# A hybrid decoder layer on eight cores: small product groups wait for their bank when the program is built, and the sample recurrence is spread between the convolution's products

**Trace summary.** How to read it: one execution, slowest core, us unless ns; L and a number is a source line. 1 busy time by engine, 2 the same in 40 slices (tenths; PEclk the granted TensorE clock), 3 DMA queues, 4 the chain that set the end, 5 groups by cost and what they waited for, 6 DMA issues and landing times.

```text
span 1617.3 us, 28059 instructions; the slowest of 8 cores (1605.1 to 1617.3 us)
## 1 busy us (share of the span) xinstructions
PE 1520.7 (94%) x9411; PEld 1477.4 (91%) x9411; DVE 731.6 (45%) x1433; ACT 720.7 (45%) x1427; POOL 268.5 (17%) x512
## 2 busy tenths in 40 slices
PE   6999989899998999999899999899998989999996
PEld 5999989899997999988899999899988988989985
DVE  3441356644326843055654413774225664433146
ACT  4112573751148512285573125831247356411266
POOL 3211111121121221111112113121111110111110
PEclk9999989999999999999999999999999996999998
DMA  8965834378567896564357658698664443565661
GB/s 248 297 186 166 235 114 135 94 221 246 182 187 234 245 312 199 159 183 151 110 158 236 196 179 250 183 296 256 197 172 153 145 146 95 179 182 179 195 180 71
DMA packets 83454, 305.40 MB, mean 189 GB/s; under 512 B 9538, under 2 KB 12498, under 8 KB 82548
## 3 DMA queue, kind: packets, MB, share of 16 engines
q0 software_dynamic: 73040, 283.97, 59.2%
q1 hardware_dynamic: 10276, 19.65, 3.7%
HBM read 292.83 MB, written 10.75 MB: 188 GB/s over the span
## 4 chain that ended last, share of the span: by engine, by line
PE 80%; DMA 7%; DVE 5%; ACT 4%; issue 3%; SPq 0%; DVEq 0%; ACTq 0%; POOLq 0%
PE ps_bank L485 79%; DMA sb_wring<-f1b 2%; DMA sb_wring<-f2a 2%; ACT L535 1%; DMA sb_wring<-f2b 1%; DVE sb_hB L539 1%; ACT sb_xnB L535 1%; PE ps_bank L509 1%; DMA sb_hB<-x 1%; DVE sb_xnB L539 1%; ACT sb_ta L535 0%; PE ps_bank L517 0%; ACT sb_WA L535 0%; DVE sb_tb L544 0%; DMA sb_wring<-wpg 0%
## 5 line engine op out<-in xcount | busy, mean ns | idle before, releaser
L485 PE MATMUL ps_bank<-sb_xnA,sb_wring 128*128 128x344 f32 x2208 | 399.5, 325 | 23.1 <-DVE sb_WA L544 7.0
L485 PE MATMUL ps_bank<-sb_xnB,sb_wring 128*128 128x344 f32 x2208 | 395.4, 323 | 6.6 <-ACT sb_xnB L535 4.7
L485 PEld LDWEIGHTS ps_bank<-sb_xnA,sb_wring 128*128 128x128 f32 x2208 | 360.4, 192 | 32.6 <-issue 32.0
L485 PEld LDWEIGHTS ps_bank<-sb_xnB,sb_wring 128*128 128x128 f32 x2208 | 357.3, 190 | 13.3 <-issue 12.6
L485 PE MATMUL ps_bank<-sb_WA,sb_wring 128*128 128x344 f32 x1872 | 330.7, 322 | 8.3 <-DMA sb_wring<-f1b 5.2
L485 PE MATMUL ps_bank<-sb_WB,sb_wring 128*128 128x344 f32 (+1 forms) x1904 | 334.0, 320 | 1.0 <-DVE sb_wring L539 0.6
L485 PEld LDWEIGHTS ps_bank<-sb_WA,sb_wring 128*128 128x128 f32 x1872 | 302.0, 189 | 13.1 <-issue 12.8
L485 PEld LDWEIGHTS ps_bank<-sb_WB,sb_wring 128*128 128x128 f32 x1904 | 308.4, 190 | 2.7 <-issue 2.6
L635 POOL DMA_DIRECT2D sb_wring<-f2a x132 | 69.7, 528 | 354.3 <-PE ps_bank L485 292.2
L635 POOL DMA_DIRECT2D sb_wring<-f1a x132 | 69.9, 538 | 274.5 <-PE ps_bank L485 258.4
L535 ACT ACTIVATE sb_tg0A<-sb_tg0A 128x344 f32<-128x344 f32 x78 | 38.2, 489 | 171.9 <-DVE sb_tg0A L539 171.8
(11 more groups left out here) (201 smaller groups left out, 1650.3 us busy)
## 6 DMA issues: line engine op xcount, KB each, us to landing
sb_wring<-f1a POOLq DMA_DIRECT2D x132, 512.0 KB, 7.9
sb_wring<-f2a POOLq DMA_DIRECT2D x132, 512.0 KB, 5.9
sb_wring<-f1b POOLq DMA_DIRECT2D x48, 704.0 KB, 5.3
sb_wring<-f2b POOLq DMA_DIRECT2D x48, 704.0 KB, 5.3
sb_wring<-wca POOLq DMA_DIRECT2D x24, 512.0 KB, 5.5
sb_wring<-wo POOLq DMA_DIRECT2D x24, 512.0 KB, 4.8
sb_wring<-wpg POOLq DMA_DIRECT2D x24, 512.0 KB, 9.0
sb_wring<-wg POOLq DMA_DIRECT2D x12, 512.0 KB, 6.6
```

Source lines behind the costliest of these rows:

```text
L485: ins = e.matmul(out.ap, a.ap, b.ap, start=(first and i == 0), stop=(last and i == n_ - 1))
```

**Timings so far.**

- median of 3 runs: 1616.84 us (1616.22 to 1619.04)
- the profiled execution's own time: 1618.81 us
- its span on the slowest core (core 5): 1617.3 us
- spans of the 8 cores: 1605.1 to 1617.3 us
- TensorE busy: 1520.7 us, 94% of the span
- VectorE, ScalarE, GpSimd busy: 731.6, 720.7, 268.5 us
- mean granted TensorE clock: 0.973
- TensorE in the chain that ended last: 80%

**Reference program.**

```python
def decoder_layer(x, p, s0, conv0, ng, ...):
    h = x + 0.5 * rms_norm(swiglu(rms_norm(x, ng[0]), f1_gate, f1_up, f1_down), ng[1])
    mix, s_new, conv_new = token_mixer(rms_norm(h, ng[2]), s0, conv0, ...)
    h = h + rms_norm(mix, ng[3])
    h = h + 0.5 * rms_norm(swiglu(rms_norm(h, ng[4]), f2_gate, f2_up, f2_down), ng[5])
    gate = jax.nn.sigmoid(rms_norm(h, ng[6]) @ w_ple_gate)
    return h + rms_norm((p @ w_ple_proj) * gate, ng[7]), s_new, conv_new

def token_mixer(u, s0, conv0, ...):
    q, k, v, g, r, cb, cc, ch = split(u @ w_in)
    log_a = log_sigmoid(r @ w_gate_up + b_gate) / 16
    # per head, token by token (computed in chunks):
    #   S_t = diag(a_t) S_{t-1} + k_t^T v_t ;  o_t = q_t S_t
    o, s_new = gla_chunked(q, k, v, log_a, s0)
    o = rms_norm(o, gla_norm_g) * silu(g)
    full = concat([conv0, cc * ch])
    oc = cb * sum(conv_w[j] * full[:, j:j + t_len] for j in range(3))
    return concat([o, oc]) @ w_out, s_new, full[:, -2:]
```

**Patch.** There are four parts.

1. A yielded request can carry `room`, a number of banks. The loop takes such a group as ready only when that many banks, of those that are not held, will be free in the model's time; until then the other stream may go. The small groups of the mixer (gate logits, cumulative decay, chunk steps, norms, key transposes) ask for one or two.
2. `sample_gla` no longer uses stream B's normalised tile as its scratch, but 1536 words of the weight ring, an entry without a load. So the last tiles too do convolution channels 1 to 3 inside the loop over chunks, and up to two pieces of the sample work follow each of their nine products.
3. The sample states and the scratch are pinned entry by entry; stream B's `release` goes on past them, and `pump` places new loads around them. They stand in the ring's order ahead of convolution channels 1 to 3. The limit of 20 entries is counted from the oldest pinned one.
4. In the last tile's last gate the square goes to VectorE, and a Ln of one column of the gate is put on ScalarE ahead of it.

```diff
-            if smp:
-                o += [(sg_d, 0, k * 1024, (k + 1) * 1024) for k in range(4)]   # was behind the loop over c
+            if smp:
+                o += [(sg_d, 0, k * 1024, (k + 1) * 1024) for k in range(4)] + [(None, 0, 0, SCRATCH)]
             for c in range(1, 4):
                 o += halves(wca_d, c) + [(wcb_d, c, 0, 1024)]
...
         def pump(limit=None):
             freed = min(s.rel for s in streams)
+            kept = [k for s in streams for k in s.pins if k < freed]
...
-                if i - freed >= NWS or (limit is not None and i >= limit):
+                if i - min(kept + [freed]) >= NWS or (limit is not None and i >= limit):
                     return
...
+                    for k in kept:
+                        if place[k][0] < lo + words and lo < place[k][1]:
+                            lo, moved = place[k][1], True
...
-            S.rel = S.wi if S.pin is None else min(S.wi, S.pin)
+            S.rel = S.wi
...
-            last_pass = T.idx >= len(tiles) - 2
-            if last_pass:
-                for c in range(1, 4):
-                    yield from conv_chunk(S, T, c)
-                if ns:
-                    S.pin = S.wi
...
-                yield pe([wv_(S, T, "kt", 0, 2 * n), wv_(S, T, "qtz", 0, 4 * n)])
+                yield pe([wv_(S, T, "kt", 0, 2 * n), wv_(S, T, "qtz", 0, 4 * n)], room=2)
                 ams[s] = step_a(s)
...
             for s in range(nch):
                 yield from prep(s)
                 if prev is not None:
+                    yield pe([prev[2].v(512, 1024)], room=1)
                     step_d(*prev)
                 if done_c < 4:
-                    yield from conv_chunk(S, T, done_c)
+                    for k in range(3):
+                        yield from conv_unit(S, T, done_c, k)
+                        for _ in range(BESIDE):
+                            if go:
+                                go = yield from piece()
                     done_c += 1
-                for _ in range(EACH):
-                    if go:
-                        go = yield from piece()
                 kb, k0 = kz_at(s)
-                yield pe([ams[s], kb.v(k0, k0 + 512), Sr[gk["k"] % 2].v(0, 256)])
+                yield pe([ams[s], kb.v(k0, k0 + 512), Sr[gk["k"] % 2].v(0, 256)], room=2)
                 bo, oq = step_c(s, ams[s])
...
+                    final = N is None and m == 7 and S is streams[1]
+                    if final:
+                        act(S.rT.v(0, 1), Ref(t.base, t.lo, t.lo + 1, t.ap[:, 0:1]), AF.Ln, cst.v(C_ONE, C_ONE + 1), 0.5)
-                    sqr(q2, omr(False))
+                    sqr(q2, omr(False), "dve" if final else "act")
...
-                rd, wr, hot = asks[k]
+                rd, wr, hot, room = asks[k]
                 if P.blocked(rd, wr):
                     continue
                 r = P.ready("pe", rd, wr)
+                if room:
+                    open_ = sorted(P.ready("pe", [], [b_.v(0, 512)]) for b_ in banks[2:]
+                                   if b_.name not in held and not P.blocked([], [b_.v(0, 512)]))
+                    if len(open_) < room:
+                        continue
+                    r = max(r, open_[room - 1])
```

More of the change, by code:

```diff
@@ L32 @@
 NWS = 20
+SCRATCH = 1536
+BESIDE = 2
 COMPUTE = ("pe", "act", "dve", "pool")
@@ L348, in __init__ @@
         self.ntg = 0
-        self.pin = None
+        self.pins = []
         self.uc = None
@@ L625, in pump @@
                 lo = wst["pos"]
-                if lo + words > RW:
-                    lo = 0
+                moved = True
+                while moved:
+                    moved = False
+                    if lo + words > RW:
+                        lo, moved = 0, True
+                    for k in kept:
+                        if place[k][0] < lo + words and lo < place[k][1]:
+                            lo, moved = place[k][1], True
                 if any(place[k][0] < lo + words and lo < place[k][1] for k in range(freed, i)):
@@ L632, in pump @@
                 wst["issued"] += 1
+                if d is None:
+                    continue
                 dst = WR.v(lo, lo + words, r=True)
@@ L649, in get @@
             w.all = WR.v(base, top)
+            w.base, w.index = base, i
             return w
         def release(S):
-            S.rel = S.wi if S.pin is None else min(S.wi, S.pin)
+            S.rel = S.wi
             pump()
@@ L689, in both, with pe @@
             return Ref(ref.base, ref.lo, ref.hi, ref.ap.unsqueeze(1).to_broadcast([128, 2, n]))
-        def pe(reads, writes=(), hot=False):
-            return (list(reads), list(writes), hot)
+        def pe(reads, writes=(), hot=False, room=0):
+            return (list(reads), list(writes), hot, room)
         def tgate(S, n):
@@ L971, in mixer @@
                 c = hi - lo
+                yield pe([W.v(o["kz"], o["kz"] + n)], room=1)
                 bk = nb()
@@ L985, in mixer @@
             yield from conv_chunk(S, T, 0)
-            yield pe([sps[k](0, 256, secs[k][1] - secs[k][0]) for k in range(len(secs))])
             E2 = wv_(S, T, "E", 0, 2 * n, r=False)
@@ L990, in mixer @@
             for pp in range(2):
+                yield pe([sps[k](0, 256, secs[k][1] - secs[k][0]) for k in range(len(secs))], room=1)
                 bk = nb()
@@ L1122, in step_d @@
                      reads=[W.v(0, 4 * n), t3], writes=[W.v(0, 4 * n)])
-            last_pass = T.idx >= len(tiles) - 2
             sg = None
-            if last_pass:
-                for c in range(1, 4):
-                    yield from conv_chunk(S, T, c)
-                if ns:
-                    S.pin = S.wi
+            if T.idx >= len(tiles) - 2:
                 sgs = []
@@ L1134, in mixer @@
                     sgs.append(w)
-                    release(S)
+                    if ns:
+                        S.pins.append(w.index)
+                w = yield from get(S, None, 0)
                 if ns:
-                    sg = sample_gla(S, T, sgs, kz_build)
-            done_c = 4 if last_pass else 1
+                    S.pins.append(w.index)
+                release(S)
+                if ns:
+                    sg = sample_gla(S, T, sgs, w.base, kz_build)
             def piece():
@@ L1149, in prep @@
             def prep(s):
-                yield pe([wv_(S, T, "kt", 0, 2 * n), wv_(S, T, "qtz", 0, 4 * n)])
+                yield pe([wv_(S, T, "kt", 0, 2 * n), wv_(S, T, "qtz", 0, 4 * n)], room=2)
                 ams[s] = step_a(s)
             if ns:
-                for _ in range(FIRST):
-                    go = yield from piece()
+                go = yield from piece()
             while T.idx > 0 and not gla_done[T.idx - 1]:
                 yield None
+            done_c = 1
             for s in range(nch):
@@ L1175, in mixer @@
                 yield from conv_chunk(S, T, c)
-            yield pe([prev[2].v(512, 1024)])
+            yield pe([prev[2].v(512, 1024)], room=1)
             step_d(*prev)
@@ L1223, in mixer, with sample_gla @@
             yield from boundary(S, T, pend, seen, 4, 4, eps1, [(fA_d[1], 0, 0), (fA_d[1], 0, 1024)])
-        def sample_gla(S, T, sgs, kz_build):
+        def sample_gla(S, T, sgs, base, kz_build):
             n, npr = T.n, T.npr
             W, o = S.W, T.o
+            yield pe([wv_(S, T, "kt", 0, 2 * n)], room=1)
             kz_build(npr, n)
-            kept = S.xn.v(2048, 2560, 0, NS, r=True)
+            kept = WR.v(base + 1024, base + 1536, 0, NS, r=True)
             act(kept, W.v(o["kz"], o["kz"] + 512, 0, NS), AF.Copy)
@@ L1236, in spread @@
                 for b in range(G):
-                    lo = (g % 2) * 1024 + b * 512
-                    act(S.xn.v(lo, lo + 512, 0, NS, r=True), vts.v(0, 512, 0, NS), AF.Copy, scale=cst.v(C_ID + g * G + b, C_ID + g * G + b + 1, 0, NS))
+                    lo = base + b * 512
+                    act(WR.v(lo, lo + 512, 0, NS, r=True), vts.v(0, 512, 0, NS), AF.Copy, scale=cst.v(C_ID + g * G + b, C_ID + g * G + b + 1, 0, NS))
             def decay(g, pp):
@@ L1251, in sample_gla @@
                 yield "unit"
-                if g + 1 < ng:
-                    spread(g + 1)
                 new = []
@@ L1257, in sample_gla @@
                     bk = yield from hold()
-                    base = (g % 2) * 1024
+                    at = base
                     prs = []
@@ L1261, in sample_gla @@
                         hd = 2 * pp + hh
[L1262 to L1265, removed]
+                        rv = WR.t[0:NS, at:at + 512 * G].bitcast(F32R).rearrange("p (a b) -> p a b", a=G)[:, :, hd * 128:(hd + 1) * 128]
+                        prs.append((WR.v(base + 1024 + pp * 256 + hh * 128, base + 1024 + pp * 256 + (hh + 1) * 128, 0, NS, r=True),
+                                    Ref(WR.name, at, at + 512 * G, rv)))
+                    yield pe([WR.v(at, at + 512 * G)], [bk.v(0, 256)])
                     mm(bk.v(0, 256), prs)
@@ L1269, in sample_gla @@
```

(9 more changed lines are left out.)

**After the run.** New time over old: 0.9926, so faster.

The changed kernel takes 1608.64 us (median of 6 runs, 1605.83 to 1610.92) against 1618.49 us (6 runs, 1616.22 to 1620.84) for the kernel before: 9.9 us less by the medians. The recorded ratio is 0.9926 with a 95% interval of 0.9901 to 0.995, which lies nearer to 12 us. Its profiled execution took 1609.45 us, with a span of 1607.7 us on the slowest core, core 2 (before: core 5).

A forecast was written before the change was run, and what follows sets the result against it. The prediction took TensorE to bound the kernel. It summed 6 us (first two mixers), 11 us (last mixer) and 1.2 us (end) to about 18 us, giving 1599 us, range 1586 to 1612, with chance 0.86 of faster.

The forecast's parts named there:

- 6 us for the first two mixers: First two mixers: asking for room lets the other stream go; half of 12.4 us idle time and missing clock won.
- 11 us for the last: Last mixer: B's nine convolution products laid between the sample pieces win 10 to 12 us of missing clock.
- 1.2 us for the end: Kernel end: the 1.28 us table load moves ahead of the wait, winning 1.2 us.
- the wait of 4.5 us: First mixer: four products stand 4.51 us for the convolution's last VectorE pass, the other stream's products behind them.
- 15.6 us of missing clock: Last mixer: TensorE at 0.91, 0.58 and 0.73 of its clock while A lacks weights; 1.8 + 8.4 + 5.4 us.
- The strongest way to the other side: Last mixer: A stopped while B's one-scratch piece chain outlasts its nine products; low clock eats 12 us, about 1622 us.

The follow-up runs named there:

- two variants with the same order there: The changed kernel without its early Ln and VectorE square, 1606.91 us; and the changed kernel with 28 entries allowed ahead of a pinned one, 1603.0 us.

**Why the prediction was right on the side and the range, and where its sum failed.**

The prediction was 1599 us, from 6 us for the first two mixers, 11 us for the last and 1.2 us for the end. The measured gain is 9.9 us, about half. The main cause of the measured outcome is the asking for banks, with the requests that carry it: added alone to the kernel before it brought the time to 1603.8 us, 14.7 us less, while the whole change brought 1608.6 us. By the mean span of the cores over all executions the plain requests are worth 10.5 us, the count of banks 6.6 us more, and the other parts together give back 3.8 us (0.4 to 7.2). The loss lies in the last mixer and its feed-forward (in the profiled executions 319.4 us before, 305.5 us with the asking alone, 313.7 us in the changed kernel), and the limit of 20 entries counted from the pinned states accounts for it as far as the scatter lets one see: with 28 entries allowed the sum is 307.3 us and the mean span 5.0 us less.

So the side was right, but the sum was off twice and in opposite ways: the asking for banks, for which it had 6 us, brought 14.7 us by itself, and the rest, for which it had 12 us, cost 4.8 us of time (medians of 4 and 6 executions). That the total still fell in the range is in part luck.

**The first two mixers: 6 us forecast, 3.6 us measured (4.5 and 6.5 us in the profiled executions of two variants with the same order there), and not by the forecast mechanism.** The step was that the wait of 4.5 us would vanish and half of the idle time and of the missing clock would be won, as the other stream's work is only taken from later. The wait did vanish. But idle time and fillers together were 12.8 us in the first mixer before and 13.5 us after: the request made the idle time visible to the builder's model, and it laid 31 useless products there instead of 8. What they won is clock: missing clock fell from 6.9 to 2.3 us and from 6.3 to 1.9 us. With the fillers left out of the first two pairs of tiles both mixers went back to 131.2 and 131.0 us (before: 131.2 and 129.8), with 11.2 us idle, 6.7 and 7.5 us of missing clock, and 0.92 and 0.94 of the clock on the slowest core; the mean span grew by 4.4 us. The Trainium skill, "TensorE: Matmul & The Clock Gate", section "The HAM clock gate", says that the gate follows how busy TensorE has been, and passes either half of its pulses or all of them. The mean clock of 0.92 in a mixer without fillers and of 0.96 with them, on two cores with the same real work, agrees with the first; means like these can't show the two levels themselves. The prediction had counted the missing clock of the second mixer only and had not seen fillers at all.

**The last mixer: 11 us forecast for the new place of the pieces, 5.7 us measured for everything there.** The step was that loads held up by the pinned states leave stream A without weights, and that pieces laid between the convolution's products win back 10 to 12 us of 15.6 us of missing clock. It credited the wrong part. With the asking for banks alone, the pin and the pieces left as they were, the last mixer fell from 156.0 to 142.4 us, although the loads still stood as long as before (GpSimd between 1280 and 1380 us: 66.0 us behind products of TensorE and 18.0 us behind a pass of VectorE). In the kernel before, on its slowest core, no wait of TensorE between 1215 and 1385 us ends with a load; where A has nothing ready the builder lays fillers and B's small products.

The step also took missing clock for time. In the last mixer with its feed-forward missing clock fell by 9.3 us (18.4 to 9.1), and the same 1761 useful products did take 7.9 us less. But 0.7 us of idle time and 1.5 us of fillers came on top, 5.7 us remain, and the asking alone explains more than that: it had 20.4 us of idle time and fillers there, the changed kernel has 32.9 us, the kernel before 30.7 us. Against the asking alone the new place of the pieces wins 4.2 us on the useful products and loses 12.5 us of idle time and fillers, as far as two profiled executions show it.

**The strongest way to the other side was in part what happened.** The prediction named stream A being stopped by the limit and B's chain of pieces with one scratch buffer; it expected low clock over a longer stretch and 12 us lost from it. The limit's half of that is the loss that was measured, 5.0 us of mean span won back with 28 entries allowed. It came as idle time and fillers at a good clock, not as low clock. The single scratch buffer was not tried alone; with 28 entries allowed the kernel is as short as with the asking alone (1593.1 and 1594.2 us of mean span), which leaves it no loss that can be seen.

**The end: 1.2 us forecast, none measured.** The step took the table load of 1.28 us to lie on the path that ends last, because ScalarE waited for TensorE just before it. It lies beside that path. In the kernel before, B's last eight VectorE passes began at 1607.10, right behind A's eight additions, while B's norm factor had been finished at 1605.50 (timeline of the kernel before):

```profile
1603.69 3.50 DVE L539 TENSOR_TENSOR sb_hA<-sb_hA,sb_WA 128x344 f32<-128x344 f32 x8
...
1605.01 0.49 ACT L535 ACTIVATE sb_rqB<-sb_ta 128x344 f32<-128x344 f32 x1
1607.10 3.98 DVE L544 SCALAR_TENSOR_TENSOR sb_WB<-sb_WB,sb_ngl,sb_rqB 128x344 fp32r<-128x344 f32 x8
```

With the load moved ahead, the factor is ready 2.5 us before VectorE is free. The embedding and the end took 69.1 us before, 68.0 us in the changed kernel and 67.3 us with this part undone, so what little was won there did not come from the load. The Trainium skill, "ScalarE: Activation LUTs", section "What ACT_TABLE_LOAD costs", gives about 1283 ns for a load, and about 1380 ns for a drain with it. The trace agrees with the first (1.28 us) and shows no time for the second: with the load moved ahead it began 0.01 us behind one activation, and the next began 0.02 us behind it. The size was right and the place was wrong.

**What to carry to other kernels.**

A wait that disappears from a trace is not yet time won: look at what the engine does in its place (here fillers, on a line of their own), and count idle time and fillers together. Missing clock that is won back (9.3 us here, 7.9 us of it on useful products) is time only as far as idle time and fillers do not grow beside it. When the resource that a request needs is named at the moment of choice, as here the banks, the whole order improves; when work is moved and resources are pinned for it, count the limit that the pin sets for the other stream, and test each part by itself, since a part that costs about 4 us can hide in a change that wins. And compare kernels by several executions: two profiled ones were 9.6 us apart where the kernels are 3.8.

**What the runs showed that was not expected.**

- The added requests of the small groups, with no bank counted, shortened the first two mixers from 131.2 and 129.8 us to 125.2 and 124.4 us; 1.3 and 3.4 us of that were given back in the stretches behind them.
- With these requests but no count of banks the last mixer kept 18.7 us of missing clock and took 154.4 us, and with it 12.7 us and 142.4 us. Which of the requests does this, and by which wait it is won, was not separated.
- The cores of one execution differ by more than the effects looked for: 1594.8 to 1607.7 us in the changed kernel's profiled execution, and the slowest core was another one than in the kernel before. On the two slowest cores the first mixer took 130.9 and 131.0 us, while the means of the 8 cores were 131.2 and 129.1 us.
